# Head norm weight moved to the output weights, rotation in one swapped product, new instruction orders

### What is the reference?

```python
def apply_rope(x, cos, sin):                      # x: (b, l, heads, 64)
    xr = x.reshape(b, l, h, 2, 2, 16)             # axis, half, frequency
    x0, x1 = xr[..., 0, :], xr[..., 1, :]
    y = stack([x0 * cs - x1 * sn, x0 * sn + x1 * cs], axis=-2)

def mlstm_merge(h, o, gain):                      # 4 heads x 128, gain: 512 values
    hn = h * rsqrt(mean(h * h, axis=-1) + EPS)
    hn = hn.reshape(b, l, 512) * gain
    return hn * sigmoid(o)

y_m = mlstm_merge(hm, om, mlstm_norm)
y_a = window_attention(apply_rope(qa) * 64 ** -0.5, apply_rope(ka), va, ka_c, va_c, attn_sink)
x = x + g_a * (concatenate([y_m, y_a]) @ w_out)
x = x + g_f * conv_glu(modulate(rmsnorm(x, norm_ffn), sh_f, sc_f), w_up, ffn_conv_w, ffn_conv_b, w_down)
return rmsnorm(x, final_norm)
```

### What does the change do?

The mLSTM norm weight (gain) is no longer multiplied into the output gate of each token tile. It comes as 128x4 values in place of a 128x512 broadcast, is halved as before, and scales the four output weight tiles that multiply the mLSTM heads, together with the adaLN gate. The columns of the attention query and key weights are reordered inside a head, so that the two halves of a rotated pair lie 32 columns apart, and the rotation table likewise; the swapped product is then one instruction with a reversed axis. The orders of all engines but SyncE and the order of the buffers of the exponentials are replaced. Of the orders, the TensorE line where the last projections end and attention goes on is shown, then its continuation.

```diff
-    gainh = A("gainh", [128, 512], F32)
+    gainh = A("gainh", [128, 4], F32)
...
                 w.wait_ge(d_wout[i // 4], 64)
-                e.tensor_tensor(wout[i][:], wout[i][:], gabc[:], ALU.mult).then_inc(v_wout, 1)
+                if i < 4:
+                    w.wait_ge(v_gain, 1)
+                    e.scalar_tensor_tensor(wout[i][:], wout[i][:], gainh[:, i:i + 1], gabc[:], ALU.mult, ALU.mult).then_inc(v_wout, 1)
+                else:
+                    e.tensor_tensor(wout[i][:], wout[i][:], gabc[:], ALU.mult).then_inc(v_wout, 1)
...
-                w.wait_ge(v_gain, 1)
                 early_blocks_free(w, i)
                 w.wait_ge(a_rt, n)
-                e.scalar_tensor_tensor(og[i][:], rt[(n - 1) % 2][:], 1.0, gainh[:], ALU.add, ALU.mult).then_inc(v_og, 1)
+                e.tensor_scalar(og[i][:], rt[(n - 1) % 2][:], 1.0, None, ALU.add).then_inc(v_og, 1)
...
     def rope(e, src, nh, t, t1, t2):
         cosb = ropet[:, t, 0, :].unsqueeze(1).to_broadcast([128, nh, 64])
-        s4 = src.rearrange("p (h a f q) -> p h a f q", h=nh, a=2, f=2)
-        t24 = t2[:, 0:nh * 64].rearrange("p (h a f q) -> p h a f q", h=nh, a=2, f=2)
-        sin4 = ropet[:, t, 1, :].rearrange("p (a f q) -> p a f q", a=2, f=2)
+        swapped = src.rearrange("p (h f r) -> p h f r", h=nh, f=2)[:, :, ::-1, :]
+        sinb = ropet[:, t, 1, :].rearrange("p (f r) -> p f r", f=2).unsqueeze(1).to_broadcast([128, nh, 2, 32])
         e.tensor_tensor(t1[:, 0:nh * 64].rearrange("p (h d) -> p h d", h=nh), src.rearrange("p (h d) -> p h d", h=nh), cosb, ALU.mult)
-        for f in range(2):
-            ins = e.tensor_tensor(t24[:, :, :, f, :], s4[:, :, :, 1 - f, :], sin4[:, :, f, :].unsqueeze(1).to_broadcast([128, nh, 2, 16]), ALU.mult)
-        return ins
+        return e.tensor_tensor(t2[:, 0:nh * 64].rearrange("p (h f r) -> p h f r", h=nh, f=2), swapped, sinb, ALU.mult)
...
+_HD = np.arange(64).reshape(2, 2, 16).transpose(1, 0, 2).reshape(64)
-_QH = np.concatenate([2064 + 64 * h + np.arange(64) for h in (0, 4, 1, 5, 2, 6, 3, 7)])
+_QH = np.concatenate([2064 + 64 * h + _HD for h in (0, 4, 1, 5, 2, 6, 3, 7)])
...
 PE_PLAN = (
...
-    "c1s4Y0s6o3r2s4C6Y3r0K3p4s6v3s6s4o1s6Y3s4s6s4C6p4s6o0s4Y1s6v2s4K0s6o3C4o0p4s6K0v1s4s6Y0s4s6C4b1b2S3p6s4S1s4s6Y0s4s6p4s6s6"
-    "s4Y0s6s4p6s4s4s6Y0s4s6p4s6s6s4Y0s6s4p6s4s4f6Y0p4h6S0B4Y1b2f4h6S0B4b1f4m0B6b1O0h4f6S1O0h4m2S3B6b1O2f6O0h4S1m2B6O0b1f6O2h4"
+    "s6c1o3p4s6c1s6s4Y3s6s4v2C4K3p6s4r0o3C4s6Y1r3s4s6o1s4K0v2C4s6o0s4p6S0S1b2s4b3s6Y2s4s6s4B6b0p4s6s6B4Y0b2s6s6s4p6s4s4s6Y0s4"
+    "s6p4s6s6s4Y0s6s4p6s4s4s6Y0s4p6s4s4s6Y0s4s6p4s6s6s4Y0f6p4h6S0Y2f4B6b1h6S0f4m0B6b1O0O1h4f6S0m1B4b2h4O0S1f6O2B4m3b1h4O1S0O2"
...
 PT_PLAN = (
-    "012340123012340123401234012340123401234012563401256012340125601234012560123401"
+    "012340123012340123401234012340123401234012356401235012460123501246012350124601"
```

More of the change, by code:

```diff
@@ L188 @@
 PE_PLAN = (
[L189 to L192, removed]
@@ L193 @@
-    "c1s4Y0s6o3r2s4C6Y3r0K3p4s6v3s6s4o1s6Y3s4s6s4C6p4s6o0s4Y1s6v2s4K0s6o3C4o0p4s6K0v1s4s6Y0s4s6C4b1b2S3p6s4S1s4s6Y0s4s6p4s6s6"
-    "s4Y0s6s4p6s4s4s6Y0s4s6p4s6s6s4Y0s6s4p6s4s4f6Y0p4h6S0B4Y1b2f4h6S0B4b1f4m0B6b1O0h4f6S1O0h4m2S3B6b1O2f6O0h4S1m2B6O0b1f6O2h4"
-    "S0m1B6b0O1O0f4m1B6T2b0T3O1h4f6S2O1m3h4S0B6b2O0f6O1h4S2m0O0B6T1b2T3f4O0m1B6u3b0f4O1h6O2m1S3h4B6b3S1O0f6O1T0T2w3h4u1S0w2m3"
-    "u0B6O1b3f6O3h4w0m1S2B6b3O1T0T2f6O1m0u2u3h4B6O0S1f4O2m1w0B4O1T0T2h6O1f4w0m2h6u3O1O0w2m0u1T0T3O2w0O1m2u3u1O0T2T3w4O1w0u1u0"
@@ L197 @@
[L197 to L200, removed]
@@ L201 @@
-    "u1d0w2u0d1w2u1d0w2d0u1d0w2u0d1w2u1d0w2u0d1w2d1u0d1w2u1d0w2u0d1w2u1u0w2w1u2u0w1w2d1u0d1w2d1d0d1u0d2w1u2d0w1u0d2w1d2d0d2u0"
-    "d1w2u1d0w2u0d1w2d1d0d1u0d2w1u2d0w1u0d2w1d2d0d2d0d1d0d1d0d2d1d0d2"
+    "a0t0t1a2k0k1t2t3k0k1c2c0j1c3c1t0t1t2t3k0k1k2k3t0t1c2j4c5k0k1q4q0j1c2c1c0Q3c4q5Q2t3q6t2t1t5c3Q6c7q2Q1k5q6k1Q0k2q5k0Q1t2q3"
+    "Q1t2q0s4t1t2Q3s4q0Q1k2q3k0k1k2s4Q0s6q1s4Q0c3q1Q0g2p4q0s6s4Q1c2q0s4s6Q1c3q0j1j2p4s6c1Q0s6s4c2Q0c3s4s6c0A1c2v1v3v1K0K2v3C4"
+    "v0C4K1K2A3c0C6v1K2c3A0c1C4v0K2A3C6K1c2c0A1v3C4c1K0c2A0v3c0C6A1K2c3o1v0A1c2C4o0K1A3c2C6o0K1A3C4v0K1c2o0c1A0c2C6A0o3K0v1C4"
@@ new lines @@
+    "c0C6o1Y2A3c0A1v2p4K0Y1o2s4s6c0s4Y1o3s4s6c2A3C4K0v3C4p6A0s4o1s4s6Y0c2s4c1s6o3p4s6v2s4s6Y0K1c3s4o1s4C6c0p4s6o1s6s4Y3K1v0s4"
+    "s6c1o3p4s6c1s6s4Y3s6s4v2C4K3p6s4r0o3C4s6Y1r3s4s6o1s4K0v2C4s6o0s4p6S0S1b2s4b3s6Y2s4s6s4B6b0p4s6s6B4Y0b2s6s6s4p6s4s4s6Y0s4"
+    "s6p4s6s6s4Y0s6s4p6s4s4s6Y0s4p6s4s4s6Y0s4s6p4s6s6s4Y0f6p4h6S0Y2f4B6b1h6S0f4m0B6b1O0O1h4f6S0m1B4b2h4O0S1f6O2B4m3b1h4O1S0O2"
+    "B6m1b0f4h6O0T1T2S3O0f4B6m1b2h6O1S0O2m1f4T0B6T1O2h4f6S0O3m1b2B4b0h4u2S0O1O0f6m3B4b1T3h4T1S0O0O1B6m0b2w3f4h6O0S1O2f4u0m1T3"
@@ new lines @@
+    "B6T2O1h6S2O1m0b2f4w3B6u2h6O0S1O3f4m1w2B6T1T0h6O2S0O3f4m0u1h6O0O2w3f4m0u1T2T0h6O3O1m0w2u1u3O0T2T4O5m0w1O0w1O2u1u3w0w1u0T2"
+    "T3w1u2u0w1w2u1u0w2w1u2u0w1w2u1u0w2w1u2R0w1R0u2u0w1w2u1u0w2w1u2u0w1w2u1u0w2w1d2d0d1d0d1d0d1d0d1d0d1d0u1u0w2w1d2d0d1d0d1d0"
+    "d1d0d1d0d1d0u1u0w2w1d2d0u1d0w2d0u1d0w2u0d1w2u1d0w2u0d1w2u1u0w2w1u2u0w1w2u1u0w2w1u2u0w1w2u1u0w2w1u2u0w1w2u1u0w2w1u2u0w1w2"
+    "u1u0w2w1u2u0w1w2u1u0d2d1d2d0d1w0d1d0d1d0d1d0w1d0d1d0d1d0d1d0u1u0w2w1d2d0d1d0d1d0d1u0d1w2u1d0w2d0u1d0w2u0d1w2u1d0w2u0d1w2"
@@ L203 @@
+    "u1u0w2w1u2u0w1w2u1u0w2w1u2u0w1w2u1u0w2w1u2u0w1w2u1u0w2w1u2u0w1w2d1d0d1d0d1d0d1d0d1d0d1d0u1u0w2w1d2d0d1d0d1d0d1d0d1u0d1w2"
+    "d1u0d1w2u1d0w2u0d1w2d1u0d1w2u1d0w2u0d1w2u1d0w2d0u1u0w2w1u2u0w1w2u1u0w2w1u2u0d1d2w3d0w1d0d2d1u0u1w2w3u4u5w6w0d1d2d1d2d0d1"
+    "d0d1d2u3d4w0u1d2w3d4u2u0w1w3u2u0d1d2d3w0d1d0w1d0d1d0d1d2d0d1d2d0"
 )
 ACT_PLAN = (
-    "xxxtxktkxccxCkCcxkcxCxKCtxcxcCtxcxCkkkcCxcCckcxcCkCkxtCqKxqKxcqCcqssCssstCqqcqkCkqcCqkcCqkkcKqCqkcqkCqgkggcKqcCqscssscCc"
-    "CcCccCCccCCscCssvsscCCvC0vv0ocoC0vc0oC0ccC0Coc0oCc0v0oc0o0pspssossp0sossssvs0sscsscCCpsccsssCCoscCpCsoscssCopsp0Csvsssss"
@@ L207 @@
[L207 to L210, removed]
+    "xxxtxktkxkkxcKccxCCcxCCxtxxkkktxKxcckkkCKxcCcxqccCqxtCxcqxqkCqkkqtkqcCCsqsqkCkksqgsqsckqggsqscCsqscCKKscqssqcsscCCcCcvCC"
@@ new lines @@
+    "CvcvCcc0CCccCvCccC0CccCoC0vc0oCc0oCco0Ccc0CoC0vcop0Cc0Cp0sssocosscp0vsosss0cscopCsCsspscCsoCcCsosspCsscoCs0sssspcvs0Cosp"
+    "rs0ssovsros0bssssspbbBsspsbssssssspssssspsssspssssspssspfBphbfyBhbfyBnhbNfyBhbyfBnbhNBfTyhnbnyfBNNhfTyBnhbbNnfyBNhubTyfB"
+    "nUbhNBnfyNuhTnyfBNUbhnuBfyNUhTyfBnhNunfyNUhuTyfnnUhNNuuyTUnUNunuUNUuTUuuUUuuUUuuUUuuUUuRURuuUUuuUUuuUUuuUUuuUUuuUUuUuUuU"
+    "uUuUuuUUuuUUuuUUuuUUuuUUuuUUuuUUuuUUuuUUuuUUuuUUuuUUuUuUuUuUuUuUuuUUuuUUuuUUuuUUuuUUuuUUuuUUuuUUuuUUuUuUuUuUuUuUuUuUuuUU"
@@ L211 @@
+    "uuUUuuUUuuUUzzzZuuuuUUUUzzZzZuzzUuZUzuuUUuuUUzZzzzzzz"
 )
 DVE_PLAN = (
[L213 to L220, removed]
+    "aXXaXtXkktkkXcXcCCcDCXcCDXtttXkXkkkXtXkkcXCqcqCcDCXcXqCcqtttXXqkXCqkckcCCqkODqtcqttCqkDqkkDkmqcqgpCqmcqCmcqCpDcCmcCmAcDC"
@@ new lines @@
+    "cvCcCDKKvDsvKKAcCKDAscCcsCKAvKDcCAscCDKcCAcCsvAcKCcDCoDAscCsKoAcsCKoAvKcCosADcCAcsCKoDscCAosAcCvspKmocoCmAsKcCspADommcCc"
+    "opCDKmmcsCDopcCoKmDmcCpDorrvmmsKcpCsovmKmosopSmmBwpmwmBwwpmmwwwpmwmpmmpmmpmfpShSHBfShMfHBxxhSHBMfhSHBMxxfxShBMHxfxThSHBM"
+    "xfxSxhMfHBTxhSBHMxfShxMBHxuSfUTxhBMxHGfxShxMuHBfxUSThMxBHGfuUShMxHBGxfTShMxHxfuxUxhMGHufUTxxhMGHxuuUUMxRGTGxxuUuGUGTuUGu"
+    "UuGUGuUuGUGuUuGUGuUuGUGuUGuUuGUGuUuGUGuUuGUGuUuGUGdddddddddddduUuGUGdddddddddddduUuGUGddudUGdudUGudUGudUGudUGuUuGUGuUuGU"
@@ L221 @@
+    "GuUuGUGuUuGUGuUuGUGuUuGUGuUuGUGuUuGUGuUuGUGuUuGUGuUudUddddGddddddGddddddduUuGUGdddddddudUGudUGdudUGudUGudUGudUGuUuGUGuUu"
+    "GUGuUuGUGuUuGUGuUuGUGuUuGUGuUuGUGuUuGUGdddddddddddduUuGUGdddddddddudUGdudUGudUGudUGdudUGudUGudUGudUGduUuGUGuUuGUGuUuGUGu"
+    "UudUdGdZGdddZuuuUUuGGUUdGdGddddZdddduUZduGUdGuuUUZGGuUudUddGddGddZddZdddZddZZZ"
 )
 POOL_PLAN = (
-    "11QxxxxkkxxkDxakxxCDxxDkxkkxAADxkxDqxqDxqqxqqDqqkkqDqkDqkkqqkqkDqkqov111111111111AADDDDVVVsVsVDVVsAAsVDVsAsVAsVsVADVsAsA"
-    "sVAsAsAVAAsVsDDDD11Vs11DVsVsObbfsfOfuuubBfyHBbfyBHbfybBHfynbBHfyHbnByHfBbfybnBHfnyHbfyBHBfbnbnyBfHybBHfnnyHbBfyHbnnyBHBy"
@@ L225 @@
-    "unHnyHunnullllllnnllluuddddddddduuuuulllullludddddduuuulllullludddddduldzzZzzZzzZzzZzzZzzzzzz"
+    "11QxxxxkkxkkxaxDxDxCxkkxkkxxAADqqxxDqxqxxqkDqkkqkqDqqkqkkkqqqqvDqo111111111111ADDVVVDAVVsAsVDAVsADVsADDAVsAsVAsDVAVDsAsV"
+    "AsDVsAAsVssVDsDsDD11VVsD11sVOsOfbfBbBfuuubfyHBbfyHBbfnyHBbfyHBbnBHyfbfyHnBnbfyHBbfnyHBnbfyHBbnByHnfbfyHBnbfyBHnbfyHBbnyH"
+    "nyHunnyHunullllllnllluuuddddddddduuuulllllludddddduuuuulllllludddddduuldzzzZzzZzZzzZzzZzzzzzz"
 )
@@ L245, in build @@
     gateb_d = inp("gate_b", [128, 16])
-    gain_d = inp("gain", [128, 512])
+    gain_d = inp("gain", [128, 4])
     sink_d = inp("sink", [128, 8])
@@ L1597, in _rope_table @@
         tab[:, 1, d] = -np.sin(ang) if half == 0 else np.sin(ang)
+    tab = tab[:, :, _HD]
     return np.ascontiguousarray(tab.reshape(NT, 128, 2, 64).transpose(1, 0, 2, 3)).astype(np.float32)
@@ L1609, in _consts @@
     return c
-_QH = np.concatenate([2064 + 64 * h + np.arange(64) for h in (0, 4, 1, 5, 2, 6, 3, 7)])
-_KVG = np.concatenate([np.arange(2576, 2832), np.arange(2048, 2064)])
```

(5 more changed lines are left out.)

### What does the profiler show before the change?

One profiled execution on the slowest core, in us unless ns is written; L12 is line 12 of the kernel. 1 busy time (PEld: TensorE's weight loads), 2 busy tenths in 40 slices (PEclk: granted clock), 3 DMA queues, 4 the chain that ended last, 5 costly groups with the idle time before them and its releaser, 6 DMA issues.

```text
span 958.2 us, 18105 instructions; the slowest of 8 cores (948.0 to 958.2 us)
## 1 busy us (share of the span) xinstructions
PE 843.4 (88%) x5868; PEld 465.3 (49%) x5868; DVE 612.2 (64%) x1214; ACT 476.4 (50%) x845; POOL 362.2 (38%) x450
## 2 busy tenths in 40 slices
PE   0267899999988866879999999999999999999996
PEld 0144455555544434445555554555545554455452
DVE  0165876756566565788986665556655566666677
ACT  0264655734588765689997430234402342133553
POOL 3155556486434404777753800015000042001243
PEclk9987999999999956899999999999999999999998
DMA  9969600937910323122137530124201161000124
GB/s 138 216 149 216 123 1 5 129 43 91 119 17 1 51 61 67 46 89 67 46 92 130 102 64 1 23 44 89 45 1 23 23 110 23 2 0 12 68 110 175
DMA packets 38859, 67.36 MB, mean 70 GB/s; under 512 B 3184, under 2 KB 22640, under 8 KB 38768
## 3 DMA queue, kind: packets, MB, share of 16 engines
q0 software_dynamic: 29696, 37.79, 26.8%
q1 hardware_dynamic: 9072, 28.43, 8.9%
HBM read 95.60 MB, written 8.39 MB: 109 GB/s over the span
## 4 chain that ended last, share of the span: by engine, by line
PE 71%; DMA 8%; issue 6%; ACT 6%; DVE 5%; POOL 3%; DVEq 0%; POOLq 0%; ACTq 0%; SPq 0%
PE pp L547 46%; PE pp L773 15%; DMA xbuf<-x 4%; PE pp L667 3%; ACT pT L880 2%; DMA wada<-w_ada 2%; PE pp L625 2%; DMA adst<-w_ada 2%; DVE hsum L1228 1%; PE pp L567 1%; DVE sTm L1208 1%; DMA x<-x 1%; PE pp L580 1%; PE pp L746 0%; ACT hsum L938 0%
## 5 line engine op out<-in xcount | busy, mean ns | idle before, releaser
L547 PE MATMUL pp<-hxT,wub 128*128 128x410 bf16 (+3 forms) x1760 | 320.2, 337 | 0.5 <-DVE x L1255 0.3
L547 PEld LDWEIGHTS pp<-hxT,wub 128*128 128x128 bf16 x1760 | 169.8, 98 | 141.2 <-issue 8.2
L1002 ACT ACTIVATE fac<-pp,ffcw 128x410 f32<-128x410 f32 (+1 forms) x110 | 76.2, 693 | 148.7 <-PE pp L547 145.2
L1009 ACT ACTIVATE fac<-fac 128x410 f32<-128x410 f32 (+1 forms) x110 | 59.7, 544 | 119.9 <-DVE fac L1292 119.9
L1281 DVE SCALAR_TENSOR_TENSOR fac<-pp,ffcw,fac 128x410 f32<-128x410 f32 (+2 forms) x110 | 70.8, 644 | 75.0 <-ACT fac L1002 74.8
L1312 DVE TENSOR_TENSOR x<-pp,x 128x512 f32<-128x512 f32 x128 | 87.6, 686 | 31.1 <-PE pp L773 30.5
L773 PE MATMUL pp<-wdb,qT 128*128 128x512 bf16 x384 | 103.7, 379 | 0.0
L773 PE MATMUL pp<-wdb,kT 128*128 128x512 bf16 x320 | 89.9, 379 | 0.0
L880 ACT ACTIVATE pT<-pp 128x1024 bf16<-128x1024 f32 x78 | 76.4, 1025 | 21.9 <-PE pp L625 21.4
L1427 POOL DMA_DIRECT2D wub<-w_up x22 | 12.3, 560 | 192.7 <-PE pp L547 187.0
L1292 DVE SCALAR_TENSOR_TENSOR fac<-pp,ffcw,fac 128x410 f32<-128x410 f32 (+1 forms) x110 | 70.2, 638 | 3.3
(11 more groups left out here) (201 smaller groups left out, 1464.7 us busy)
## 6 DMA issues: line engine op xcount, KB each, us to landing
wub<-w_up POOLq DMA_DIRECT2D x22, 512.0 KB, 5.2
xbuf<-x SPq DMA_DIRECT2D x16, 512.0 KB, 10.0
adst<-w_ada POOLq DMA_DIRECT2D x16, 512.0 KB, 8.0
x<-x SPq DMA_DIRECT2D x16, 512.0 KB, 3.5
out<-x SPq DMA_DIRECT2D x16, 512.0 KB, 2.6
wdb<-w_down POOLq DMA_DIRECT2D x22, 256.0 KB, 9.3
wada<-w_ada POOLq DMA_DIRECT2D x8, 512.0 KB, 18.5
wq<-w_qk POOLq DMA_DIRECT2D x8, 256.0 KB, 32.0
```

The source lines that it names most:

```text
L547: ins = e.matmul(ps1(b)[:, c0_:c0_ + n], lhs(k), rhs(k), start=(k == 0), stop=(k == KC - 1))
L1002: e.activation(fac[f][:, 0:o1 - o0], ps1(bank_of[("upa", i)])[:, o0 - i0:o1 - i0], AF.Identity, bias=ffcw[:, c, 3:4], scale=ffcw[:, c, 1:2 ...
L1009: e.activation(fac[f][:, 0:o1 - o0], fac[f][:, 0:o1 - o0], AF.Gelu_apprx_tanh).then_inc(a_gelu, 1)
```

### How long did it take before?

| what | value |
|---|---|
| time, median of 3 runs | 964.25 us (964.01 to 966.78) |
| the profiled execution's own time | 960.02 us |
| span of its slowest core | 958.2 us (cores 948.0 to 958.2) |
| TensorE busy | 843.4 us, 88% |
| VectorE busy | 612.2 us, 64% |
| ScalarE busy | 476.4 us, 50% |
| GpSimd busy | 362.2 us, 38% |
| chain that ended last | TensorE 71%, DMA 8%, issue 6%, ScalarE 6%, VectorE 5%, GpSimd 3% |

### What did the forecast say?

TensorE was taken to bound the kernel, with VectorE off the chain for most of the time. The terms 3 + 4 + 1.5 - 6.5 gave about 2 us faster: 962.5 us, range 952 to 972 us.

### Faster or slower?

The kernel now needs 0.57% less time.

| | before | after |
|---|---|---|
| time, median | 964.45 us (4 runs) | 958.39 us (957.85 to 959.78, 4 runs) |
| ratio to before | | 0.9943, 95% interval 0.9915 to 0.997 |
| repeated on another chip | 958.72 us (23 runs) | 956.63 us (12 runs), ratio 0.9967, 95% interval 0.9943 to 0.9992 |
| profiled execution, its own time | 960.02 us | 957.85 us |
| span of its slowest core | 958.2 us | 956.3 us |

A forecast was written before the change was run, and what follows sets the result against it.

The forecast's parts named there:

- The edits' worth on the path: Whole kernel: of 12 us VectorE saving little lies on the path; convolution's waits for VectorE were 4.5 us, 3 us won.
- The saving in VectorE time: VectorE: output gate about 8 us and rotation 4.5 us less, 12 us together.
- The output gate: VectorE, 16 tiles: 927 ns each should fall near 421 ns with one input, about 8 us saved.
- The rotation: Query and key tiles: one swapped product for two saves 141 ns for each of 32 tiles, 4.5 us.
- The scaling of the output weights: VectorE, output weights: scaling them should cost the same as before.
- The seven slots more at the bare end of attention: After the last projection: 33 slots for 26, 12 us longer for 5.5 us of full-clock work, a loss of 6.5 us.
- What the stretch ahead of it gives back: Before the last projection: loses those seven slots and may recover 4 us, where TensorE idled 7.9 us of 60.
- The orders behind attention: Elsewhere and at the end: finer interleaving may bring 1 to 2 us.
- The other side: Longer bare attention keeps its full price, also in the clock behind it; work ahead gives nothing back; about 970 us.

### Why was the prediction right, and where it was wrong?

The forecast was 962.5 us in a range of 952 to 972 us, a little faster; measured were 958.39 us and a ratio of 0.9943, and on a second chip 0.9967. The direction and the range held. Several steps behind it did not. The two largest errors, some 8 us in the front of the kernel and some 7 us the other way in its back, nearly cancelled, and that was luck.

**The main cause.** What remains of the change is mostly the gain of the arithmetic edits, as far as the intervals tell: with the edits alone on the old orders the ratio was 0.9974 (0.9953 to 0.9995), some 2.5 us; with the new orders alone on the old code it was 0.9996 (0.9974 to 1.0018). The intervals overlap, so a small share of the orders is not excluded. The new orders move much and net nothing measurable. Their front part (up to the end of attention) gives 7 to 10 us: with the edits in and the old orders behind it the ratio was 0.9903 with it and 0.9974 without, and with the new orders behind it 0.9967 and 1.0067, each pair on one chip. Their back part (the sweep and the ConvGLU mixer) costs 6 to 9 us by the same four ratios (1.0067 for 0.9974 behind the old front, 0.9967 for 0.9903 behind the new one), each pair across two chips. The first measurement's 6 us is more than these parts add up to on the other chips (3 us); its interval covers both, and no run here shows a further cause.

**The edits' worth on the path, forecast 3 us: right in size.** The edits alone gave 2.5 us. The way there was less right. The forecast tied it to TensorE's waits for VectorE's part of the convolution, 4.5 us in the kernel before; with the edits alone on the old orders 3.6 us of these waits were left, and attention ended no earlier. In the profiles of that kernel the time lay behind attention, 575.0 us for 577.6 us, and those were taken on two chips, so the place of the 2.5 us stays open. So does the edit that brings it: with both edits and the new orders the ratio was 0.9967 (0.9943 to 0.9992), and with the norm weight put back into the output gate 1.0004 (0.9971 to 1.0037), two intervals that overlap.

**The saving in VectorE time, forecast 12 us: mis-sized.** With the edits alone on the old orders VectorE was busy for 605.9 us, for 612.2 us before, which is 6.3 us and half of the forecast. The output gate was to save 8 us, from a mean of 927 ns to the 421 ns of a like-sized instruction, 16 times. The new instruction had its forecast price in the typical case (median 428 ns), but the old one's median was 693 ns and not 927: the forecast compared a mean that holds waits beside GpSimd instructions with a single instruction without one. Those waits stayed, up to 1277 ns for one instruction, so the mean went to 593 ns with the old orders and to 677 ns with the new ones, 5.3 and 3.9 us saved. The rotation was to save 4.5 us, from the difference of the means (2 x 414 - 687 ns for each of 32 tiles). The means did come out so (678 ns for 2 x 414 on the queries, 280 ns for 2 x 213 on the keys), but the records of instructions in a row overlap, and the busy time fell by 1.0 us on the queries (11.9 to 10.9 us) and 1.0 us on the keys (5.5 to 4.5 us). The Trainium skill (VectorE: DVE Perf Modes, section "Mode 2×_2P — use both read ports for one tensor") says that an operation with one input tensor can handle two fp32 elements in a cycle when input and output are in SBUF, where one with two tensors cannot; 693 to 428 ns for 512 elements agrees. The Trainium skill (SBUF — State Buffer, section "SBUF: two separate sides") says that such an instruction, or one with two SBUF inputs against a GpSimd instruction that reads SBUF, takes a port pair in turn with GpSimd and that the one that comes second waits for the whole instruction; the trace agrees, with 1.18 us for an output gate begun during a GpSimd instruction and 0.43 us for one beside an idle GpSimd. The new orders took back more than the edits saved: on the old code they raised VectorE's busy time from 612.2 to 630.4 us, and in the changed kernel it was 625.0 us. A part of it is the masks of the exponentials, which went from 690 to 814 ns on average over 30 (691 ns with the edits alone on the old orders) while their median stayed (692 and 693 ns).

**The scaling of the output weights, forecast at the same price: nearly right.** The median of the four rewritten instructions was 1276 ns for 1218 ns, 0.2 us in all. Their mean in the changed kernel, 1472 ns, holds one of 2068 ns.

**The seven slots more at the bare end of attention, forecast as 12 us longer for 5.5 us of work at full clock: right.** (A slot is the score product and the exponential for one pair of a query tile and a key block; the bare end is what stands behind the last value or output-gate projection.) From the end of the last value or output-gate projection to the last attention product the kernel before took 44.7 us for 26 slots, and the changed one 57.2 us for 33, which is 12.5 us more and 1.72 and 1.73 us for each slot. TensorE was busy for 31.24 us at a granted clock of 0.62 and then for 39.33 us at 0.63, which makes an estimated 5.4 us more work at full clock.

**What the stretch ahead of it gives back, forecast as those 5.5 us and 4 us of waits: this step failed, and with it the sign of the front.** The stretch shrank by 18.4 us (197.0 to 178.6 us on the slowest core, 196.2 to 177.7 us by the median of the cores), not by 9.5. Waits were the part that the forecast had: TensorE idled 5.1 us less. Its busy time fell by 13.2 us and not by 5.5. The score and value products account for 5.3 us of it (17.5 to 15.6 us and 14.2 to 10.8 us), although only three of the seven slots came out of this stretch and four from ahead of the last input tile. Another 5.5 us are what the forecast left out: it moved slots and left everything else in place, but 32 projection matmuls had moved too, ahead of the last input tile, where TensorE is idle for 60 of 128 us anyhow; that first stretch grew by 0.9 us on the slowest core. The remaining 2.4 us are spread over other products; the granted clock was 1.00 for 0.98, and how much of them it accounts for was not separated. Over all cores the sum of both stretches was -5.9 us where the forecast had +2.5.

**The orders behind attention, forecast as 1 to 2 us won by finer interleaving: this step failed too, in sign.** They cost 5 to 8 us in every trace with the new back (582.1 to 583.0 us from the end of attention to the last down product, for 575.0 to 577.6 us with the old one). The time is idle time of TensorE in the sweep, 20.8 to 21.0 us with the new back and 16.1 to 17.1 us with the old one (medians over the cores, up to the last forward product). On the slowest core the waits for VectorE on the backward product and on the update of the backward state came to 12.4 us, for 4.2 us before, and those for ScalarE fell from 3.2 to 0.4 us. They come with the new orders of this part whatever the front is: 13.7 us for VectorE with the old front, and 3.5 us when the old orders follow the new front. Which of the reordered VectorE stages delays them was not isolated.

**The other side, a time of about 970 us.** The longer bare stretch was to keep its full price and to lower the clock in the sweep behind it, with nothing given back ahead of it. It did keep its price, but the stretch ahead gave back more than that. The kernel with new front and old back (0.9903) shows that the sweep behind the longer stretch takes what it took before: 576.2 us from the end of attention to the last down product.

### What carries over to other kernels?

When a change replaces the order of a whole kernel, cut both traces at the same events (last input, last projection, last product of a stage) on all cores before believing the total: here -5.9 and +5.2 us hid behind spans that differ by 2 us. Count every stage that crosses such a cut and not only the ones that you look at: the price of the slots moved into the bare end was forecast within 0.5 us, and the gain ahead of it was missed by 9 us, of which 5.5 us are projections that had moved too. Orders of the two sides of a clean cut could be combined here; a hybrid of the new front and the old back was about three times as far ahead of the kernel before as the change itself (0.9903 for 0.9967). Price a rewritten instruction by its median and minimum, old and new alike, and its mean by what runs beside it; and take a saving over many instructions in a row from the busy column, not from count times mean.

### What did the runs show of the hardware that was not expected?

- A VectorE instruction can take several times its own time beside GpSimd's work: 2.67 us for a 128x410 convolution output whose median was 576 ns in the kernel before, while GpSimd computed from 206.17 to 208.23 us. A one-input instruction that reads and writes SBUF was held as well, 1.18 us for 0.43 us.
- A `scalar_tensor_tensor` on 128x1024 tiles (bf16, with an fp32 second tensor) took 1276 ns where the `tensor_tensor` on the same tiles took 1218 ns (medians of four each).
- A PSUM-sourced `tensor_tensor` that reads its input with a reversed middle axis took 678 ns for 128x512 fp32, and the one beside it without the reversal 682 ns.
- The bare end of attention had a granted clock of 0.62 over 44.7 us in the kernel before and of 0.63 over 57.2 us after. TensorE's waits there were for the exponentials of ScalarE (13.4 us in 18 waits of the score products after), although ScalarE was busy for only 39.7 of the 57.2 us.
